# Conditioning weights ahead of most of x, two channel blocks for each quarter of x, and the later conditioning tiles moved behind the convolution

## The chip, the cores and the metric

The kernel runs on all 8 cores of one Trainium2 chip. Each core computes one of the 8 sequences of the batch from its own x and c and from the same parameters; the cores do not talk to each other. The metric is the device time of the slowest core, in microseconds (us). A profile shows one execution on the slowest of its cores, here core 0.

## The reference

```python
for layer in range(2):
    shift, scale, gate = split(silu(c) @ ada_w[layer] + ada_b[layer], 3)
    h = rms_norm(x, norm_g[layer]) * (1.0 + scale) + shift
    y = conformer_conv_mixer(h, ...) if layer == 0 else dilated_attention_mixer(h, ...)
    x = x + gate * y

def conformer_conv_mixer(h, w_in, conv_w, conv_b, ln_g, ln_b, w_out):
    val, glu_gate, z = split(h @ w_in, 3)
    u = val * sigmoid(glu_gate)
    u = causal_depthwise_conv(u, conv_w) + conv_b        # 31 taps
    u = silu(layer_norm(u, ln_g, ln_b))
    return (u * silu(z)) @ w_out
```

A sequence has 2048 positions of 1024 channels. The change is in layer 0 and in what is fetched ahead of layer 1.

## The kernel before

The five engines run five instruction streams that are written by hand, each in the order of its Python code. They meet only at counting semaphores. A `wait_ge` holds an engine, and all that stands behind it on that engine, until the count is there.

**Start.** SyncE (SP) issues the 16 tiles of x (128 positions each, 0.5 MB). GpSimd (POOL) issues the weight loads, which turn float32 into bfloat16 on the way: 1 MB is read and 0.5 MB written for a load of `ada_w` or `w0` (a block of 128 channels of val and of glu_gate). Four tiles of x make a quarter, `tg`. For a quarter ScalarE (ACT) squares and sums four tiles (`norm_square`, L750) and takes the root (`norm_root`, L757). VectorE (DVE) inverts it (L938) and scales two of the four tiles (L947), POOL the other two (L1315). TensorE (PE) turns the quarter in eight blocks (`transposes`, L460) into four banks of PSUM, from which DVE copies each block into `hT` (L988). When all eight loads of `ada_w` for shift and scale (`load_ada`, L1327) are there, `modulation` (L413) makes them into `modT` and `modA`, with which `hT_scale` of ACT (L789, blocks 0 and 4) and of DVE (L995, the other six) scales `hT` in place, a quarter at a time.

**Projection and convolution.** `ag_tile(n)` (L484) is 16 matmuls of 128x512: channel block `cc = n // 4`, quarter `r = n % 4`. ACT takes the sigmoid (L802), DVE multiplies (L1035) into `ub`, and SP writes that to memory (L366) and reads each finished block back in another layout (L381), as `READ_AT` says. `conv_tile(m)` (L501, 12 small matmuls) follows `CONV_LAG` = 9 steps behind, and needs the block that was read back and a matrix of taps. DVE makes two quarters of each pair of tap matrices (L1017), POOL the other matrix (L1350, `tap_matrix(2 * cc + 1)`). Each `wsl` slot holds one block's weights, two slots in turn. From step 32 the loop projects z (`z_tile`, L532, 8 matmuls) beside the last convolutions.

**Later tiles.** `later(k)` makes the gate of layer 0 (`k` 0 to 3: 8 matmuls at L437) and shift, scale and gate of layer 1. Its data come by `load_later` (L1303) into two slots in turn, and a load waits for the `later` two before it. Before, `later(0)` to `later(3)` stand in the convolution loop behind steps 26, 28, 34 and 38.

**Tail of layer 0.** `turn0` turns the normalised convolution (the turning loop of `TAIL` steps), beside the rest of z and, ten steps behind, the output projection (L545).

Of the kernel before, what the change touches and what calls it, by code (L numbers as in the profile page):

```python
# [8 lines left out]
ALU = mybir.AluOpType  # L9
# [72 lines left out]
CONV_LAG = 9  # L82


READ_AT = {4 * _cc + 5: _cc for _cc in range(8)}
# [14 lines left out]
LATER_A = {n: k for k, n in enumerate((26, 28, 34, 38))}  # L100
LATER_Z = {n: k + 4 for k, n in enumerate((0, 1, 4, 5, 12, 13, 16, 17))}
# [88 lines left out]
def build():  # L190
# [7 lines left out]
    w0s_in = [nc.alloc_semaphore(f"w0s_in{i}") for i in range(2)]  # L198
# [77 lines left out]
    wsl = [ar.alloc([8, 256], BF16) for _ in range(2)]  # L276
    ub = ar.alloc([16, 128], BF16)
# [77 lines left out]
    def sp_program(e):  # L355
        e.dma_start(out=vecs[:, :], in_=vecs_d).then_inc(sem["vecs_in"], 16)
        e.dma_start(out=cT[:, :], in_=cT_d).then_inc(sem["cT_in"], 16)
        for tt in range(NT):
            e.dma_start(out=xs[:, tt, :], in_=x_c[rem(tt)]).then_inc(xy_moved[tt], 16)

        e.dma_start(out=cbias, in_=cbias_d.broadcast_to([128, D])).then_inc(sem["cbias_in"], 16)
        for n in range(34):
            cc, r = divmod(n, 4)
            if n < 32:
                e.wait_ge(sem["u"], n + 1)
                e.dma_start(out=u_d[cc, 4 * r:4 * r + 4].rearrange("q c i -> c q i"), in_=ub[:, 4 * r:4 * r + 4, :]  # L366
                            ).then_inc(u_moved[r], 16)
# [6 lines left out]
            if cb is not None:  # L374
# [4 lines left out]
                for k in range(4):  # L379
                    e.wait_ge(u_moved[k], 16 * (cb + 1))  # L380
# [19 lines left out]
    def pe_program(e):  # L400
# [40 lines left out]
        def transposes(l, tg, xnb, blocks=range(8)):  # L441
# [9 lines left out]
            for c in blocks:  # L451
                pb = 4 + c % 4 if l == 0 else (6 if tg == 3 else 2) + c % 2
                if l == 0:
                    take(pb, "hT_raw", 8 * tg + c + 1)
                else:
                    take(pb, ("hT_act", "hT_dve")[c % 2], (8, 24)[c % 2] + 4 * tg + c // 2 + 1)
# [9 lines left out]
        for tg in range(4):  # L466
            transposes(0, tg, xn0[tg % 2])
# [81 lines left out]
        for n in range(32 + CONV_LAG):  # L549
            if n < 32:  # L550
                ag_tile(n)
            else:
                z_tile(n - 32)
            if 0 <= n - CONV_LAG < 32:
                conv_tile(n - CONV_LAG)
            if n in LATER_A:
                later(LATER_A[n], 6 + LATER_A[n] % 2)
        for n in range(CONV_LAG, Z_PRE):
            if n == Z_ROW:
                rows_turn()  # L560
            z_tile(n)
        for n in range(TAIL):
# [179 lines left out]
    def act_program(e):  # L742
# [812 lines left out]
```

## Time and profile before

| | |
|---|---|
| median of 3 runs | 1205.16 us (1204.75 to 1205.84) |
| the profiled execution | 1204.05 us |
| its span, core 0 | 1202.3 us (the other cores 1193.2 to 1201.0) |
| PE busy | 1088.5 us, 91% of the span |
| DVE, ACT, POOL busy | 69%, 62%, 22% |
| chain that ended last | PE 82%, DMA 6%, ACT 4%, issue 4% |

PE is the engine that works nearly all of the time, so the table is read for where it does not: PE's busy tenths in 40 slices of 30 us are 1, 2, 7, 9, 9, 9, 8, 4, 9 and then 9 almost throughout. Slices 1 to 3 are the start and slice 8 is 210 to 240 us.

### The profile page before, as it was taken

How to read it: one execution, taken by the hardware profiler on the slowest of the kernel's cores; microseconds unless marked ns; L12 is line 12 of the kernel's file. 1: busy time of each engine (PE TensorE's matmuls, PEld its weight loads, DVE VectorE, ACT ScalarE, POOL GpSimd, SP SyncE). 2: the span in 40 equal slices, each digit the busy share in tenths (PEclk: the TensorE clock that was granted, in tenths of full speed). 3: DMA queues.
4: the chain of work that ended last, by engine and by line, in shares of the span. 5: the costliest groups of instructions: out<-in, count | busy, mean ns of one | idle time of the engine just before them, and what ended most of it. 6: DMA issues, size and time to landing. Idle time of an engine off the chain costs nothing.

```text
span 1202.3 us, 28856 instructions; the slowest of 8 cores (1193.2 to 1202.3 us)
## 1 busy us (share of the span) xinstructions
PE 1088.5 (91%) x9479; PEld 672.6 (56%) x9633; DVE 831.5 (69%) x1386; ACT 744.7 (62%) x1600; POOL 262.8 (22%) x291
## 2 busy tenths in 40 slices
PE   1279998499998999999999999999999999999798
PEld 1244554256663566657666567566566666666543
DVE  2445776483797667767867867867867877776686
ACT  4231111145574487887887887887887887887810
POOL 2303334210224312112212112211211121211100
PEclk9789999799999999999999999999999999999899
DMA  9936696455401813113212221231230230320633
GB/s 236 212 56 122 124 147 122 75 80 97 71 1 25 139 23 59 37 28 58 38 27 40 49 34 29 41 54 28 37 58 14 51 58 2 63 37 10 159 123 158
DMA packets 66238, 84.86 MB, mean 71 GB/s; under 512 B 37296, under 2 KB 42032, under 8 KB 66096
## 3 DMA queue, kind: packets, MB, share of 16 engines
q0 software_dynamic: 22032, 48.87, 25.6%
q1 hardware_dynamic: 44064, 34.14, 10.0%
q8 instruction: 84, 1.38, 0.5%
q14 instruction: 58, 0.48, 0.1%
HBM read 115.60 MB, written 16.25 MB: 110 GB/s over the span
## 4 chain that ended last, share of the span: by engine, by line
PE 82%; DMA 6%; ACT 4%; issue 4%; DVE 2%; POOL 2%; DVEq 0%; SPq 0%; another core or an unknown queue 0%; ACTq 0%; POOLq 0%
PE bank L629 35%; PE bank L484 9%; PE bank L616 8%; PE bank L664 6%; PE bank L532 5%; DMA arena<-ada_w 5%; PE bank L698 4%; PE bank L545 3%; PE bank L690 3%; PE bank L681 2%; PE bank L501 2%; ACT arena L894 2%; DMA xs<-x 1%; POOL arena L1315 1%; ACT L894 1%
## 5 line engine op out<-in xcount | busy, mean ns | idle before, releaser
L629 PE MATMUL bank<-hT,arena 128*128 128x512 bf16 x2001 | 474.2, 379 | 3.3 <-ACT arena L846 0.5
L629 PEld LDWEIGHTS bank<-hT,arena 128*128 128x128 bf16 x2048 | 192.5, 98 | 186.5 <-issue 1.2
L894 ACT ACTIVATE arena<-bank,arena 128x256 bf16<-128x256 f32 (+1 forms) x768 | 277.1, 425 | 18.1 <-PE bank L664 16.8
L1175 DVE SCALAR_TENSOR_TENSOR arena<-bank,gq,arena 128x512 bf16<-128x512 f32 x192 | 208.4, 1127 | 85.0 <-ACT arena L849 84.2
L1421 POOL TENSOR_TENSOR arena<-arena 128x512 bf16<-128x512 bf16 x96 | 99.6, 1040 | 491.3 <-DVE arena L1199 491.3
L664 PE MATMUL bank<-arena 128*128 128x256 bf16 (+1 forms) x768 | 118.9, 250 | 19.3 <-ACT arena L869 12.1
L616 PE MATMUL bank<-arena,hT 128*128 128x128 bf16 x2048 | 124.7, 219 | 0.0
L616 PEld LDWEIGHTS bank<-arena,hT 128*128 128x128 bf16 x2048 | 119.9, 106 | 3.1 <-issue 2.0
L484 PE MATMUL bank<-hT,arena 128*128 128x512 bf16 x497 | 114.5, 386 | 6.8 <-DVE hT L995 3.4
L1227 DVE TENSOR_TENSOR arena<-arena 128x512 bf16<-128x512 bf16 x176 | 83.7, 476 | 51.1 <-ACT arena L894 50.1
L846 ACT ACTIVATE arena<-bank,epsb 128x512 f32<-128x512 f32 x96 | 66.2, 689 | 77.6 <-remote 46.7
L664 PEld LDWEIGHTS bank<-arena 128*128 128x128 bf16 x768 | 64.4, 98 | 54.7 <-issue 6.5
L802 ACT ACTIVATE arena<-bank 128x512 f32<-128x512 f32 x32 | 19.1, 598 | 108.7 <-PE bank L484 98.1
L484 PEld LDWEIGHTS bank<-hT,arena 128*128 128x128 bf16 x512 | 49.9, 99 | 63.5 <-issue 10.5
L869 ACT ACTIVATE arena<-bank 128x512 bf16<-128x512 f32 x96 | 57.4, 598 | 23.9 <-PE bank L629 22.5
L690 PE MATMUL bank<-arena 128*128 128x128 bf16 (+1 forms) x512 | 71.1, 242 | 0.1
L849 ACT ACTIVATE arena<-arena 128x512 f32<-128x512 f32 x96 | 60.6, 631 | 8.8
L1199 DVE CAST arena<-bank 128x512 bf16<-128x512 f32 x96 | 65.9, 687 | 0.0
L1375 POOL DMA_DIRECT2D arena<-w x80 | 43.8, 550 | 83.8 <-PE bank L629 64.5
L532 PE MATMUL bank<-hT,arena 128*128 128x512 bf16 x245 | 58.2, 383 | 1.9 <-DVE arena L1035 1.3
L460 PE MATMUL bank<-cstb,arena 128*128 128x128 bf16 x128 | 13.9, 306 | 50.2 <-POOL arena L1315 50.2
L545 PE MATMUL bank<-arena 128*128 128x512 bf16 x245 | 58.1, 379 | 0.6
(119 smaller groups left out, 1499.0 us busy)
## 6 DMA issues: line engine op xcount, KB each, us to landing
arena<-w POOLq DMA_DIRECT2D x80, 256.0 KB, 5.4
arena<-ada_w POOLq DMA_DIRECT2D x24, 512.0 KB, 9.0
xs<-x SPq DMA_DIRECT2D x16, 512.0 KB, 18.5
y<-xs SPq DMA_DIRECT2D x16, 512.0 KB, 2.6
arena<-w POOLq DMA_DIRECT2D x8, 512.0 KB, 10.0
conv_in<-arena SPq DMA_DIRECT2D x32, 128.0 KB, 5.8
arena<-conv_in SPq DMA_DIRECT2D x8, 512.0 KB, 5.8
arena<-wo POOLq DMA_DIRECT2D x16, 256.0 KB, 9.0
```

Source lines behind the costliest of these rows:

```text
L484: mm = e.matmul(banks[b][:, :], lhsT=wsl[cc % 2][:, dc, 128 * half:128 * half + 128], rhs=hT[:, dc, r * 512:(r + 1) * 512], start=(dc == 0 ...
L532: mm = e.matmul(banks[n % 4][:, :], lhsT=zsl0[cc][:, dc, :], rhs=hT[:, dc, t4 * 512:(t4 + 1) * 512], start=(dc == 0), stop=(dc == 7))
L545: mm = e.matmul(banks[pb][:, :], lhsT=gt(t4, kc)[:, tt % 4 * 128:tt % 4 * 128 + 128], rhs=wo0s[:, kc, (n % 2) * 512:(n % 2 + 1) * 512], st ...
L616: mm = e.matmul(banks[b][:, blk * 128:(blk + 1) * 128], lhsT=hT[:, dc, 512 * r + first:512 * r + last:by], rhs=w[:, dc, :], start=(dc == 0 ...
L629: mm = e.matmul(banks[b][:, :], lhsT=w[:, dc, :], rhs=hT[:, dc, r * 512:(r + 1) * 512], start=(dc == 0), stop=(dc == 7))
L664: mm = e.matmul(out, lhsT=keys[:, o:o + 128], rhs=queries, start=True, stop=True)
L690: mm = e.matmul(out, lhsT=Vt[g][:, kb, 64 * h:64 * h + 128], rhs=p_, start=False, stop=False, skip_group_check=True)
L846: e.activation(out=sdt[:, :], in_=banks[NORM_BANK[it]][:, :], func=AF.Ln, scale=1.0 / 64, bias=epsb[:, 0:1]).then_inc(sem["ln_q"], 1)
L894: x = e.activation(out=dst[:, off:off + ncol], in_=banks[4 + a % 2][:, off:off + ncol], func=AF.Exp, scale=rk)
L1175: a = e.scalar_tensor_tensor(out=dst.rearrange("p (j i) -> p j i", j=4), in0=banks[ITEM_BANK[it]][:, :].rearrange("p (i j) -> p j i", j=4) ...
L1227: e.tensor_tensor(out=pt, in0=pt, in1=em[:, None, :].broadcast_to([128, 2, 256]), op=ALU.mult).then_inc(sem["pmask"], 1)
L1421: e.tensor_tensor(out=dst, in0=src, in1=src, op=ALU.mult).then_inc(sem["ksq"], 1)
```

## The change

- SP sends four tiles of x, waits until all of the first `ada_w` is in, and then sends the other twelve. POOL issues the eight `ada_w` loads first of all, then `w0` of blocks 0 and 1.
- `AG_ORDER`: the first eight projection tiles are blocks 0 and 1 for quarter 0, then for quarter 1, and so on. The norm, the turn and the scaling of quarters 1 to 3 stand between these tiles; for them DVE and ACT scale straight out of PSUM, without the copy.
- A third `wsl` slot, in the space of two z slots, takes block 2. `CONV_LAG` is 10. The weights of blocks 5 to 7 are asked for one to three rounds of POOL's loop earlier than their place before.
- `later(0)` and `later(1)` stand in the z tiles behind the convolution, `later(2)` to `later(11)` in the turning loop, and the loads of `later(2)` onwards stand behind those of the output weights.

```diff
-CONV_LAG = 9
-READ_AT = {4 * _cc + 5: _cc for _cc in range(8)}
+CONV_LAG = 10
+AG_ORDER = [(n % 2, n // 2) if n < 8 else divmod(n, 4) for n in range(32)]
+READ_AT = {7: 0, 9: 1}
+READ_AT.update({4 * _cc + 5: _cc for _cc in range(2, 8)})
+W_SLOT = (0, 1, 2, 1, 0, 1, 0, 1)
-LATER_A = {n: k for k, n in enumerate((26, 28, 34, 38))}
-LATER_Z = {n: k + 4 for k, n in enumerate((0, 1, 4, 5, 12, 13, 16, 17))}
+LATER_A = {n: k for k, n in enumerate((12, 14))}
+LATER_Z = {n: k + 2 for k, n in enumerate((0, 1, 4, 5, 8, 9, 13, 14, 18, 19))}
...
         for tt in range(NT):
+            if tt == 4:
+                e.wait_ge(ada_in[1], 64)
             e.dma_start(out=xs[:, tt, :], in_=x_c[rem(tt)]).then_inc(xy_moved[tt], 16)
...
-        for tg in range(4):
-            transposes(0, tg, xn0[tg % 2])
+        transposes(0, 0, xn0[0])
...
                 ag_tile(n)
+                if n in (1, 3, 5):
+                    transposes(0, (n + 1) // 2, xn0[(n + 1) // 2 % 2])
...
-            if n < 3:
-                hT_scale(n + 1)
             e.wait_ge(sem["ag_mm"], n + 1)
...
             e.activation(out=sig[n % 2][:, :], in_=banks[2 + n % 2][:, :], func=AF.Sigmoid).then_inc(sem["sig"], 1)
+            if n < 3:
+                norm_stats(n + 1, xn0[(n + 1) % 2])
+            if n in (1, 3, 5):
+                hT_scale((n + 1) // 2)
...
         def load_w(cc):
-            if cc >= 2:
-                e.wait_ge(sem["ag_mm"], 4 * (cc - 1))
+            if cc == 2:
+                e.wait_ge(sem["mod_mm"], 2)
+            elif cc >= 3:
+                e.wait_ge(sem["ag_mm"], 4 * max(cc - 1, 2) if cc != 4 else 8)
...
+        for tg in range(2):
+            load_ada(tg)
         load_w(0)
+        load_w(1)
         load_taps(0)
-        for tg in range(4):
+        norm_scale(0, 0, xn0[0])
+        load_w(2)
+        load_taps(1)
+        for tg in range(1, 4):
             norm_scale(0, tg, xn0[tg % 2])
-            if tg < 2:
-                load_ada(tg)
-        load_w(1)
-        load_taps(1)
+        load_w(3)
+        load_w(4)
         for cc in range(8):
-            if cc + 2 < 8:
-                load_w(cc + 2)
+            if 1 <= cc < 4:
+                load_w(cc + 4)
             tap_matrix(2 * cc + 1)
...
-        load_later(4)
-        load_later(5)
         for kc in range(8):
             e.dma_start(out=wo0s[:, kc, :], in_=wo0_d[kc * 128:(kc + 1) * 128, :]).then_inc(sem["wo0_in"], 16)
-        for k in range(6, 12):
+        for k in range(2, 12):
             load_later(k)
```

PE's stream from its start, before: L460 are the turns, L413 the modulation, L484 the projection tiles (16 each), L501 a convolution tile.

```order
L460 MATMUL bank<-cstb,arena 128x128 x128
L413 MATMUL bank<-sc2h,arena 128x2 x128
L484 MATMUL bank<-hT,arena 128x512 x160
L501 MATMUL bank<-arena 128x128 x12
L484 MATMUL bank<-hT,arena 128x512 x16
```

The same place after, where the turns are L472, the modulation L421, the projection L495 and the convolution L512.

```order
L472 MATMUL bank<-cstb,arena 128x128 x32
L421 MATMUL bank<-sc2h,arena 128x2 x128
L495 MATMUL bank<-hT,arena 128x512 x32
L472 MATMUL bank<-cstb,arena 128x128 x32
L495 MATMUL bank<-hT,arena 128x512 x32
L472 MATMUL bank<-cstb,arena 128x128 x32
L495 MATMUL bank<-hT,arena 128x512 x32
L472 MATMUL bank<-cstb,arena 128x128 x32
L495 MATMUL bank<-hT,arena 128x512 x80
L512 MATMUL bank<-arena 128x128 x12
```

Three of the four turns moved from ahead of the projection to between its first tiles, and eleven tiles instead of ten stand ahead of the first convolution.

ACT's stream from its start, before: L750 squares, L757 is the root, L789 scales `hT`, L802 is the sigmoid.

```order
L750 ACTIVATE arena,ss<-xs 128x1024 x4
L757 ACTIVATE ss<-ss,epsb 128x4
L789 ACTIVATE hT<-hT,modT,modA 128x512 x4
L802 ACTIVATE arena<-bank 128x512
L789 ACTIVATE hT<-hT,modT,modA 128x512 x2
L802 ACTIVATE arena<-bank 128x512
```

After, the squares are L763, the root L770, the scaling L804 and the sigmoid L815; the first quarter's squares and root stand just ahead of this piece.

```order
L804 ACTIVATE hT<-hT,modT,modA 128x512 x2
L815 ACTIVATE arena<-bank 128x512
L763 ACTIVATE arena,ss<-xs 128x1024 x4
L770 ACTIVATE ss<-ss,epsb 128x4
L815 ACTIVATE arena<-bank 128x512
L763 ACTIVATE arena,ss<-xs 128x1024 x4
L770 ACTIVATE ss<-ss,epsb 128x4
L804 ACTIVATE hT<-bank,modT,modA 128x512 x2
L815 ACTIVATE arena<-bank 128x512
L763 ACTIVATE arena,ss<-xs 128x1024 x4
L770 ACTIVATE ss<-ss,epsb 128x4
L815 ACTIVATE arena<-bank 128x512
```

Roots and sigmoids now alternate, and quarter 2's squares and root stand ahead of the scaling of quarter 1.

POOL's stream in its loop over `cc` = 1 and 2, before: L1333 loads a block's weights (here those of blocks 3 and 4), L1350 is the tap matrix, L1339 loads taps, L1372 loads weights of z.

```order
L1333 DMA arena<-w 128x2048
L1350 TENSOR_TENSOR arena<-arena,cstb 128x3072
L1339 DMA arena<-taps 128x768
L1372 DMA arena<-w0z 128x1024
L1333 DMA arena<-w 128x2048
```

After, from the end of the norm: L1336 scales tiles of x, L1356 loads a block's weights, L1374 is the tap matrix, L1363 loads taps, L1400 loads weights of z.

```order
L1336 TENSOR_SCALAR arena<-xs,rs 128x1024 x6
L1356 DMA arena<-w 128x2048 x2
L1374 TENSOR_TENSOR arena<-arena,cstb 128x3072
L1363 DMA arena<-taps 128x768
L1400 DMA arena<-w0z 128x1024
L1356 DMA arena<-w 128x2048
L1374 TENSOR_TENSOR arena<-arena,cstb 128x3072
L1363 DMA arena<-taps 128x768
```

The rows alternate as before, but the load ahead of tap matrix 3 is that of block 5 and waits for 16 projection tiles, where the load of block 3 waited for 8; those of blocks 6 and 7 stand ahead of tap matrices 5 and 7 and wait for 20 and 24.

## Rows read from the trace of the kernel before

**Rows 1.** Busy time by stretch: engine busy us (instructions), clock, DMA share, GB/s.
```profile
102.60:249.60 147.00, 126.12 (x857) 70.20 (x872) 95.13 (x98) 21.46 (x35) 50.01 (x30) 0.94 0.61 110
```
**Rows 2.** Timeline of PE: start, us, operation, in brackets idle before.
```profile
71.68 8.38 PE L484 MATMUL bank<-hT,arena 128*128 128x512 bf16 x31 [3.38 <-DVE hT L995]
...
193.49 1.20 PE L437 MATMUL bank<-arena 128*128 128x256 bf16 x8 [3.04 <-DMA arena<-ada_w]
...
212.26 1.89 PE L532 MATMUL bank<-hT,arena 128*128 128x512 bf16 x7 [1.29 <-DVE arena L1035]
...
231.80 1.86 PE L437 MATMUL bank<-arena 128*128 128x256 bf16 x8 [14.59 <-DMA arena<-ada_w]
```
**Rows 3.** Chain that ended last, in order of time: start, us, what.
```profile
34.48 31.94 DMA arena<-ada_w
...
126.80 3.45 PE bank L484 x16
130.25 0.67 PE bank L501 x12
...
214.82 1.73 PE bank L532 x8
...
244.07 0.87 PE bank L437 x8
```
**Rows 4.** Timeline of ACT, start and first tiles.
```profile
18.39 1.06 ACT L750 ACTIVATE arena<-xs 128x1024 bf16<-128x1024 f32 x1 [0.92 <-DMA xs<-x]
...
19.68 1.28 ACT L757 ACT_TABLE_LOAD   x1
...
20.97 0.30 ACT L757 ACTIVATE ss<-ss,epsb 128x4 f32<-128x4 f32 x1
21.18 1.04 ACT L750 ACTIVATE arena<-xs 128x1024 bf16<-128x1024 f32 x1
...
76.69 1.28 ACT L802 ACT_TABLE_LOAD   x1 [4.75 <-PE bank L484]
77.98 0.60 ACT L802 ACTIVATE arena<-bank 128x512 f32<-128x512 f32 x1
...
102.69 0.60 ACT L802 ACTIVATE arena<-bank 128x512 f32<-128x512 f32 x1 [2.85 <-PE bank L484]
```
**Rows 5.** Timeline of DVE, POOL and PE behind the first root.
```profile
21.72 2.29 DVE L947 TENSOR_SCALAR arena<-xs,rs 128x1024 bf16<-128x1024 f32 x2 [0.18 <-DVE rs L938]
21.80 3.19 POOL L1315 TENSOR_SCALAR arena<-xs,rs 128x1024 bf16<-128x1024 f32 x2 [18.05 <-DVE rs L938]
...
25.35 3.57 PE L460 MATMUL bank<-cstb,arena 128*128 128x128 bf16 x32 [25.35 <-POOL arena L1315]
...
26.04 3.41 DVE L988 COPY hT<-bank 128x512 bf16<-128x512 bf16 x8 [2.03 <-PE bank L460]
```
**Rows 6.** DMA queues, 0 to 70 us: packets, MB, share of 16 engines (q0 POOL's, q1 SP's).
```profile
q0 software_dynamic: 1872, 5.74, 50.0%
q1 hardware_dynamic: 2736, 8.97, 43.6%
```
**Rows 7.** Timeline of POOL: loads and a tap matrix.
```profile
89.27 0.53 POOL L1333 DMA_DIRECT2D arena<-w  x1 [28.01 <-PE bank L484]
...
131.07 5.30 POOL L1350 TENSOR_TENSOR arena<-arena,cstb 128x3072 bf16<-128x3072 bf16 x1 [7.21 <-PE bank L501]
...
252.48 1.06 POOL L1303 DMA_DIRECT2D arena<-ada_w  x2 [27.83 <-DVE arena L1044]
```
**Rows 8.** Timeline of DVE: its part of a tap matrix beside POOL's.
```profile
132.38 5.61 DVE L1017 TENSOR_TENSOR arena<-arena,cstb 128x1536 bf16<-128x1536 bf16 x1
```
**Rows 9.** Issue to landing, us: w0z at 209.9; read-back L381 at 98.0, 161.5.
```profile
DMA to landing us min/median/max: 3.8/3.8/3.8
...
DMA to landing us min/median/max: 4.9/4.9/4.9
...
DMA to landing us min/median/max: 10.7/10.7/10.7
```

More of the change, by code:

```diff
@@ L76, in rem @@
     return q // 4 + 4 * (q % 4)
-CONV_LAG = 9
-READ_AT = {4 * _cc + 5: _cc for _cc in range(8)}
+CONV_LAG = 10
[3 more added lines that the diff above has]
+W_SLOT = (0, 1, 2, 1, 0, 1, 0, 1)
+W_COUNT = [W_SLOT[:cc + 1].count(W_SLOT[cc]) for cc in range(8)]
 Z_PRE, Z_ROOT, Z_ROW = 20, 14, 17
@@ L197, in build @@
     later_in = [nc.alloc_semaphore(f"later_in{i}") for i in range(2)]
-    w0s_in = [nc.alloc_semaphore(f"w0s_in{i}") for i in range(2)]
+    w0s_in = [nc.alloc_semaphore(f"w0s_in{i}") for i in range(3)]
     w0z_in = [nc.alloc_semaphore(f"w0z_in{i}") for i in range(8)]
@@ L378, in sp_program @@
                     e.wait_ge(sem["pad"], 2)
-                for k in range(4):
-                    e.wait_ge(u_moved[k], 16 * (cb + 1))
+                for k in (cb, cb + 2) if cb < 2 else range(4):
+                    e.wait_ge(u_moved[k], 16 * max(cb + 1, 2))
                 e.dma_start(out=uph[cb % 2][:, :, 2:130], in_=u_d[cb].rearrange("q (a g) i -> (q a) g i", a=8)
@@ L452, in transposes @@
                 pb = 4 + c % 4 if l == 0 else (6 if tg == 3 else 2) + c % 2
-                if l == 0:
-                    take(pb, "hT_raw", 8 * tg + c + 1)
+                if l == 0 and tg == 0:
+                    take(pb, "hT_raw", c + 1)
+                elif l == 0 and c in (0, 4):
+                    take(pb, "hT_act", 2 * tg + c // 4 + 1)
+                elif l == 0:
+                    take(pb, "hT_dve", 6 * tg + c - c // 4)
                 else:
@@ L561, in pe_program @@
             z_tile(n)
+            if n in LATER_A:
+                later(LATER_A[n], 4 + LATER_A[n] % 2)
         for n in range(TAIL):
@@ L993, in hT_scale @@
                 dst = hT[:, c, tg * 512:(tg + 1) * 512]
[L994 to L995 removed]
+                if tg == 0:
+                    e.wait_ge(sem["hT_raw"], c + 1)
+                else:
+                    e.wait_ge(sem["hT_tr"], 8 * tg + c + 1)
+                e.tensor_scalar(out=dst, in0=dst if tg == 0 else bankb[4 + c % 4][:, 0:512], scalar1=modA[:, 0, c:c + 1], scalar2=modT[:, 0, c:c + 1],
                                 op0=ALU.mult, op1=ALU.add).then_inc(sem["hT_dve"], 1)
[L998 to L1000 removed]
+        norm_rstd(0, 0, xn0[0])
+        hT_evict(0)
         for part in range(2):
@@ L1054, in dve_program @@
                         channel_stats(q, 1)
-            if n in LATER_A:
-                later(LATER_A[n], 6 + LATER_A[n] % 2)
-            k, part = divmod(n - 5, 4)
-            if n >= 5 and k < 8 and part < 2:
+            k, part = divmod(n - 6, 4)
+            if n >= 6 and k < 8 and part < 2:
                 tap_matrix(2 * k, part)
@@ L1094, in mean_rows @@
                             op=ALU.mult).then_inc(sem["diag"], 1)
+        for k in range(2):
+            later(k, 4 + k % 2)
         diagonals(0)
```

58 lines of the change are left out of this document (28 added, 30 removed).

## The prediction

> **What bounds the kernel now.** I read the busy tenths first: PE has holes at the start and around 220 us and nearly none after. Then the timeline of PE, for each hole and what ended it [rows 2]; then the chain in order of time, for the price of a tile where PE never waits [rows 3]; then the timelines of ACT, DVE and POOL in the start, since the change makes the start depend on them [rows 4, 5]. Up to the tail the path is PE's own stream. The first projection tile starts at 71.68 [rows 2]; tile 7's sigmoid starts at 102.69, so tile 7 ends at 102.6 (call that moment T) [rows 4].
>
> The stretch from T to the last convolution, 249.6, is 147.0 long [rows 1]. Its work, at 3.45 for a projection tile, 0.67 for a convolution tile, 1.73 for a z tile and 0.87 for a gate tile [rows 3], is 24 x 3.45 + 32 x 0.67 + 9 x 1.73 + 4 x 0.87 = 123.3. So PE loses 23.7 there. Named in the rows are 14.59 for the data of later(3), 3.04 for those of later(1), 1.29 for DVE's product [rows 2]. The rest is the clock behind the two long waits (L437 took 1.86 at 231.80 for a tile that costs 0.87 where PE never waits [rows 2, 3]) and a short wait for block 7's weights. All but the 1.3 hang on the late weights and loads, so 22.3 is what the change can take out.
>
> **The start, which the change remakes.** DMA work in units: POOL's queue spent 50.0% of 70 us on 5.74 MB, SP's 43.6% on 8.97 MB [rows 6], so a 1 MB load (0.52 MB written) costs 3.2 us of all 16 engines, a tile of x 1.78, taps 1.2. Before the last ada_w landed there were 16 tiles of x, cbias and 30.6 us of POOL's loads, together 60.9; it landed at 34.48 + 31.94 = 66.4 [rows 3], 5.5 beyond the sum. After, only 4 tiles of x (7.1) and 26.2 of POOL's stand ahead of it: 33.3 + 5.5 = 38.8. From that landing to the first tile it was 5.3 (71.68 - 66.4), all of it modulation and scaling that stay. Tile 0 starts at 44.1 instead of 71.7: 27.6 earlier.
>
> Then it waits for quarter 1. x goes on at 38.8 and shares the queues with blocks 0, 1 and 2 and two taps, 12.0 of work; with its own 7.1 the fourth tile lands by 57.9, I take 57.5. The last square to the end of the root took 2.88 with its table load (18.39 to 21.27) [rows 4]: root 1 at 60.5. Now the order counts. ACT must load a table (1.28) and take sigmoid 1 (0.60), to 62.4; then four squares at 1.04, the load and the root of quarter 2, 6.0 in all: 68.5. Only then do ACT and DVE reach the scaling of quarter 1, since DVE too has the norm of quarter 2 ahead of it: from root to the end of its two tiles 2.75 (21.27 to 24.01) [rows 5], six blocks at 0.43 (a copy's pace, 3.41 for eight) 2.6, and 0.3 to PE. Tile 2 starts at 74.1. PE has idled for 20 us, so I give tile 2 what tile 0 took at the low clock before, 4.9 (71.68 to 76.6, against 3.45) [rows 2, 4]: 79.0. Sigmoid 2 ends at 81.0, root 3 at 87.1 (x is long there), DVE's tiles at 89.9, product 3 at 90.5, scaling of quarter 2 and the way to PE 2.9: tile 4 at 93.4, at 4.9 again to 98.3, tile 5 to 101.7. Quarter 3 needs no norm any more, but its turn (3.57 [rows 5]) and scaling stand between tiles 5 and 6: 4.2. Tiles 6 and 7 end at **112.8 instead of 102.6: 10.2 lost**, though the start was 27.6 early. The unknown is the scaling out of PSUM, which before has no row: 0.33 a block from SBUF would be below it, a wait for POOL's two tiles of x (3.19 [rows 5]) would add at most 1 each time.
>
> At this place a rule of the Trainium skill speaks against the change. Rows first: a table load is 1.28 and the root follows at once (19.68 to 20.97) [rows 4]. "ScalarE: Activation LUTs", What ACT_TABLE_LOAD costs, puts about 1.38 us of drain beside each load. Five further loads stand on the path here; by the rule T would be 119.7, by the rows 112.8. I go by the rows.
>
> **From T on.** Work is the same: the four gate tiles move to where PE is busy (two among z tiles, two in the tail), at the same 0.87. Taken out: 22.3. Put in:
> - Tap matrices 3, 5 and 7 now stand behind loads that wait for tiles 15, 19 and 23, and convolution 6, 10 and 14 need them one tile later. POOL's load starts some 0.5 after its tile (89.27 [rows 7]; tile 3 ended at 102.6 - 4 x 3.45 = 88.8), takes 0.53 to 0.55, the matrix 5.30 [rows 7], and POOL's end to PE's start is 0.35 (24.99 to 25.35 [rows 5]): 6.7. PE has 0.67 + 3.45 = 4.12 to do [rows 3]. Wait 2.6, three times: **7.7**. No clock loss is counted: 1.29 cost none, 3.04 cost some 1.4.
> - Block 0 is read back behind tile 7 instead of in two tiles' slack. Issue is 2.3 behind the tile (98.0 against 95.7, the end of tile 5), landing 4.9 when alone and 10.7 beside loads [rows 9]; convolution 0 comes 10.35 behind T, and the loads of blocks 3 and 4 leave at T. Alone it is hidden; at 10.7 it is 2.7 late. The loads are 6.4 of work and the read some 3, so I take 9.5 and **1.5**.
> - Behind convolution 25 POOL makes the last matrix and then loads z's last weights: 0.5 + 5.3 + 0.1 + 3.8 [rows 7, 9] + 0.2 = 9.9; PE is there after three pairs of 1.73 + 0.67, 7.2. Before, the wait of 14.59 covered it: **2.7**. DVE's part of the matrix, which took 5.61 beside POOL's [rows 7, 8], 1.6 beyond the end of POOL's, delays a convolution there by less than that.
> - later(2) comes behind eight output weights (12.8 of work) that leave 2.9 behind the last convolution (252.48 [rows 7]), and the w1 loads now stand closer to the norm of layer 1: together **0.7**, between 0 and 2.5.
>
> **Sum.** 10.2 - 22.3 + 7.7 + 1.5 + 2.7 + 0.7 = +0.5. Against its own 1204.05 that is 1204.6; that execution lies 1.1 under the median, so the forecast is **1205.7**, no change that this measurement can tell (0.2%, 2.4 us).
>
> **Rivals.**
> - *The start costs less* (faster). If x's quarter 1 lands ahead of ACT, by 54, root 1 comes at 57.1 (sigmoid 0 ends at 51.0, then 6.1) and all behind it 3.4 earlier; if tiles 2 and 4 find the full clock, 2.9 more. For it: nothing in the rows says that two queues share evenly, and 7.1 of work alone would land x by 47; against: 12.0 of weights are queued first. 1199.4 with both. It decides when the fourth tile lands before 54.
> - *The three tap waits drop the clock* (slower). 2.6 is near to 3.04, which did; 3 x 1.4 = 4.2, with 1 for DVE waiting for POOL in the start: 1210.9. It decides at about 3 us of wait. Against: 1.29 dropped nothing [rows 2], and each wait here stands among tiles that keep PE busy.
> - *The drain of the table loads* (slower): five of 1.38 are 6.9, 1212.6. It is the rule named above; the rows bear against it.
> - *The early start is kept*, the quarters arriving faster than PE uses them: T at 44.1 + 8 x 3.45 + 1.5 = 73.2, 39.6 less, 1166. It would need the squares, roots and scalings of three quarters to hide behind 6.9 us of PE each; they take 13 to 19.
>
> **How the numbers follow.** Balance as summed, within 0.2%: 0.28. The cheaper start, with the read hidden: 0.34. The kept start: 0.01. Clock or port: 0.28. The drain: 0.03. Other waits behind T: 0.06. So faster 0.35, same 0.28, slower 0.37. The range runs from 1198 (cheaper start, 1.5 less for the read) to 1213 (clock, and the read's and later's upper bounds, 3 more); its own case alone gives 1203.3 to 1208.1.
>
> **What would show it.** Step by step: the first projection tile at 44 (42 to 46); tile 2 at 74 with ACT's root of quarter 2 ahead of the scaling; tile 7 ending near 113; no wait of PE for ada_w between 113 and the last convolution; three waits of 2.6 for POOL's tap matrix, 16.5 apart; one of some 1.5 for the read-back ahead of convolution 0; one of some 2.7 for z's last weights. I am wrong if tile 7 ends before 107 or after 118, or if a wait above 3 us stands in the convolutions.

## The result, and the profile after

| | before | after |
|---|---|---|
| median | 1205.5 us (1204.75 to 1206.14) | 1221.97 us (1220.76 to 1224.13) |
| after by before | | 1.0144, 95% interval 1.013 to 1.0158 |
| the profiled execution: its time, its span | 1204.05, 1202.3 (core 0) | 1222.92, 1221.4 (core 5) |
| spans of the eight cores | 1193.2 to 1202.3 | 1209.7 to 1221.4 |
| PE busy | 1088.5 us, 91% | 1110.0 us, 91% |

The change makes the kernel 1.4% slower, and 1222 lies outside the range of 1198 to 1213. The two numbers for PE's busy time cannot be set against each other: the trace of core 0 before holds 9479 of PE's 9633 matmuls. On the six cores that have all of them in both traces PE is busy for 1099.4 us in the mean before and 1107.9 after, 8.5 more with the same matmuls: a matmul at the low clock counts as busy for longer.

In some executions of any of these kernels the cores of one die show a lower granted clock and the time is up to 15% longer; the medians and ratios of the experiments are of the other executions.

Three moments cut the span: the start of tile 7's sigmoid, the start of the last convolution and the start of the first output tile. For each core they can be read from the timelines of ACT and PE.

| stretch, us | before, slowest core | after, slowest core | difference | predicted |
|---|---|---|---|---|
| start to sigmoid 7 | 102.7 | 114.6 | +11.9 | +10.2 |
| to the last convolution | 146.2 | 142.7 | -3.5 | -12.1 |
| to the first output tile | 47.7 | 56.2 | +8.5 | +2.5 |
| to the end | 905.7 | 907.9 | +2.2 | 0 |

The differences sum to +19.1, the difference of the two spans. They compare two different cores, 0 before and 5 after; in the mean of the eight cores they are +13.1, -1.9, +3.2 and +1.7, in all +16.1. The predicted column cuts the prediction's sum in the same way: of the four gate tiles that leave the convolutions (4 x 0.87), less the z tile that the longer lag puts in (1.73), 1.8 us turn up again in the third stretch, which with the 0.7 there makes 2.5.

The start first. This is PE's timeline on core 5 after the change: start, us, operation, in brackets the idle time before it and who ended it (L421 modulation, L495 projection tiles, L472 turns). It answers to [rows 2].

```profile
39.20 1.84 PE L421 MATMUL bank<-sc2h,arena 128*128 128x2 bf16 x64 [6.10 <-DMA arena<-ada_w]
...
44.12 8.39 PE L495 MATMUL bank<-hT,arena 128*128 128x512 bf16 x32 [3.08 <-DVE hT L1015]
64.10 1.86 PE L472 MATMUL bank<-cstb,arena 128*128 128x128 bf16 x16 [11.59 <-POOL arena L1336]
...
73.58 9.01 PE L495 MATMUL bank<-hT,arena 128*128 128x512 bf16 x32 [1.01 <-DVE hT L1015]
82.43 1.06 PE L472 MATMUL bank<-cstb,arena 128*128 128x128 bf16 x16
89.71 0.58 PE L472 MATMUL bank<-cstb,arena 128*128 128x128 bf16 x4 [6.22 <-ACT hT L804]
...
93.36 9.36 PE L495 MATMUL bank<-hT,arena 128*128 128x512 bf16 x32 [1.01 <-DVE hT L1015]
```

The first tile starts 27.6 us earlier than in [rows 2], and every pair of tiles then waits for the next quarter. A pair takes 9.0 and 9.4 us where two tiles at full clock take 6.9: it runs in part at the low clock, behind the time for which PE idled. Why each quarter is late stands in ACT's timeline (L763 squares, L770 the root, L815 a sigmoid, L804 the scaling), which answers to [rows 4]:

```profile
57.27 1.06 ACT L763 ACTIVATE arena<-xs 128x1024 bf16<-128x1024 f32 x1 [1.10 <-DMA xs<-x]
...
58.49 1.28 ACT L770 ACT_TABLE_LOAD   x1
59.78 0.30 ACT L770 ACTIVATE ss<-ss,epsb 128x4 f32<-128x4 f32 x1
60.10 1.28 ACT L815 ACT_TABLE_LOAD   x1
61.39 0.60 ACT L815 ACTIVATE arena<-bank 128x512 f32<-128x512 f32 x1
...
66.22 1.28 ACT L770 ACT_TABLE_LOAD   x1
67.51 0.30 ACT L770 ACTIVATE ss<-ss,epsb 128x4 f32<-128x4 f32 x1
67.71 0.76 ACT L804 ACTIVATE hT<-bank,modT,modA 128x512 bf16<-128x512 bf16 x1
...
79.28 1.28 ACT L815 ACT_TABLE_LOAD   x1 [9.20 <-PE bank L495]
...
86.69 0.30 ACT L770 ACTIVATE ss<-ss,epsb 128x4 f32<-128x4 f32 x1
```

Only the first of the roots waits for x. The scaling at 67.71 follows the root of the *next* quarter, and the root at 86.69 stands behind a sigmoid that had to wait for PE.

From tile 7 on, again PE's timeline on core 5 (L512 convolutions, L543 z tiles, L445 a gate tile). It answers to [rows 2] from 193.49 on.

```profile
123.96 3.61 PE L495 MATMUL bank<-hT,arena 128*128 128x512 bf16 x16 [2.58 <-DVE arena L1052]
128.47 0.83 PE L512 MATMUL bank<-arena 128*128 128x128 bf16 x12 [0.89 <-DMA arena<-conv_in]
...
155.91 1.34 PE L512 MATMUL bank<-arena 128*128 128x128 bf16 x12 [2.54 <-POOL arena L1374]
...
176.77 1.44 PE L512 MATMUL bank<-arena 128*128 128x128 bf16 x12 [2.54 <-POOL arena L1374]
...
197.50 1.44 PE L512 MATMUL bank<-arena 128*128 128x128 bf16 x12 [2.54 <-POOL arena L1374]
...
248.44 1.44 PE L512 MATMUL bank<-arena 128*128 128x128 bf16 x12 [2.27 <-DVE arena L1065]
...
283.37 1.87 PE L445 MATMUL bank<-arena 128*128 128x256 bf16 x8 [3.79 <-DMA arena<-ada_w]
```

The 14.59 and the 3.04 of [rows 2] are gone. In their place stand waits of 2.3 to 2.6, and behind four of them the convolution took 1.3 to 1.4 where it takes 0.83 in this view. That is the clock, as the busy time by stretch shows (stretch, its length, busy us of PE, PEld, DVE, ACT and POOL with instructions, granted clock, DMA share, GB/s):

```profile
155.90:159.90 4.00, 3.99 (x20) 2.25 (x21) 2.58 (x3) 0.00 (x0) 1.12 (x2) 0.57 0.58 61
...
160.00:176.00 16.00, 14.23 (x93) 7.38 (x91) 9.21 (x8) 2.39 (x4) 5.33 (x2) 1.00 0.68 135
176.70:180.70 4.00, 3.93 (x21) 2.30 (x21) 2.64 (x3) 0.00 (x0) 1.12 (x2) 0.59 0.65 63
```

A clock of 0.57 over 4 us is the lower of the two levels, 1.2 GHz, for most of that time. The chain has the price: the convolution and the tile behind the first wait take 1.34 and 4.62 where 0.67 and 3.45 are due.

```profile
155.91 1.34 PE bank L512 x12
157.25 4.62 PE bank L495 x16
161.87 0.67 PE bank L512 x12
162.53 3.45 PE bank L495 x16
```

That is 1.84 us lost behind a wait of 2.54, and 1.7, 1.6 and 1.8 behind the other three by the same subtraction in the chain.

### The profile page after: what moved, and what is told of

The parts are those of the page before. It is cut to its first block, busy times and chain, and to the rows that moved or that the text cites. A ratio compares the mean times of both kernels' runs of the same rounds, so it can differ in the third digit from the quotient of the medians.

```text
span 1221.4 us, 28965 instructions; the slowest of 8 cores (1209.7 to 1221.4 us)
## 1 busy us (share of the span) xinstructions
PE 1110.0 (91%) x9633; PEld 673.7 (55%) x9633; DVE 833.4 (68%) x1362; ACT 749.9 (61%) x1606; POOL 261.1 (21%) x291
## 4 chain that ended last, share of the span: by engine, by line
PE 77%; DMA 7%; ACT 5%; issue 4%; DVE 3%; POOL 3%; DVEq 0%; SPq 0%; ACTq 0%; POOLq 0%
PE bank L642 34%; PE bank L629 8%; PE bank L495 7%; PE bank L677 5%; DMA arena<-ada_w 5%; PE bank L711 4%; PE bank L703 3%; PE bank L556 3%; PE bank L543 3%; PE bank L694 2%; PE bank L595 2%; PE bank L512 2%; ACT arena L911 1%; DMA xs<-x 1%; POOL arena L1374 1%
## 5 line engine op out<-in xcount | busy, mean ns | idle before, releaser
L642 PE MATMUL bank<-hT,arena 128*128 128x512 bf16 x2048 | 484.9, 380 | 0.5 <-ACT arena L863 0.5
L495 PE MATMUL bank<-hT,arena 128*128 128x512 bf16 x512 | 123.3, 399 | 8.9 <-DVE hT L1015 6.3
L815 ACT ACTIVATE arena<-bank 128x512 f32<-128x512 f32 x32 | 19.1, 597 | 118.8 <-PE bank L495 115.2
L495 PEld LDWEIGHTS bank<-hT,arena 128*128 128x128 bf16 x512 | 51.2, 102 | 70.7 <-issue 21.5
L1052 DVE TENSOR_TENSOR arena<-bank,arena 128x512 bf16<-128x512 f32 x32 | 21.9, 687 | 71.8 <-ACT arena L815 71.8
L543 PE MATMUL bank<-hT,arena 128*128 128x512 bf16 x256 | 61.6, 389 | 0.1
```

The lines of the kernel that those rows point to most:

```text
L495: mm = e.matmul(banks[b][:, :], lhsT=wsl[W_SLOT[cc]][:, dc, 128 * half:128 * half + 128], rhs=hT[:, dc, r * 512:(r + 1) * 512], start=(dc ...
L543: mm = e.matmul(banks[n % 4][:, :], lhsT=zsl0[cc][:, dc, :], rhs=hT[:, dc, t4 * 512:(t4 + 1) * 512], start=(dc == 0), stop=(dc == 7))
L642: mm = e.matmul(banks[b][:, :], lhsT=w[:, dc, :], rhs=hT[:, dc, r * 512:(r + 1) * 512], start=(dc == 0), stop=(dc == 7))
```

## The experiments

All times are medians, each with its ratio to the kernel before on the same chip and, in brackets, the ratio's 95% interval. Chips differ a little, so differences between two of these kernels are taken from their ratios, at 1205 us for 1. Nothing is left out of the computation in any of them.

### The late half alone

The start of before, with the late modulation as the change has it: products 0 and 1 (`later(0)` and `later(1)`) stand in the z tiles.

```diff
-LATER_A = {n: k for k, n in enumerate((26, 28, 34, 38))}
-LATER_Z = {n: k + 4 for k, n in enumerate((0, 1, 4, 5, 12, 13, 16, 17))}
+LATER_A = {n: k for k, n in enumerate((12, 14))}
+LATER_Z = {n: k + 2 for k, n in enumerate((0, 1, 4, 5, 8, 9, 13, 14, 18, 19))}
```

> The kernel before with only the second half of the change: the late modulation products 0 and 1 stand behind z tiles 12 and 14, products 2 to 11 in the turning loop, their loads behind the loads of wo0; the start stays as before (all four quarters of x turned, then the projections). Theory A (the start costs, the late modulation gains): the waits for late columns in the convolution loop and the low clock behind them go, about 20 us off; two w0z waits of 1 to 2 us come back, and late product 2 waits about 3.8 us for its data at the turning loop, with 3 to 4 us of low clock behind it: 1190 to 1196 us. Theory B (the convolution loop is held by the tap matrices and the DVE anyway, and the waits for late columns only stood in front of those): no more than 5 us off, and the turning loop takes them back: 1202 to 1208 us.

Measured: 1193.59 us, 0.9901 (0.9883 to 0.9919). Theory A. PE's timeline on its slowest core, 5, has no wait for the data of a late product among the convolutions. It has one for the weights of block 7 with a slow tile behind it, which the changed kernel has not; it is there on five cores (1.7 to 3.8), and behind it the same five wait 1.1 to 4.7 for a block that is read back.

```profile
186.60 5.30 PE L484 MATMUL bank<-hT,arena 128*128 128x512 bf16 x16 [2.82 <-DMA arena<-w]
191.74 0.83 PE L501 MATMUL bank<-arena 128*128 128x128 bf16 x12
...
256.44 1.03 PE L437 MATMUL bank<-arena 128*128 128x256 bf16 x8 [1.52 <-DMA arena<-ada_w]
```

So this half of the change is worth 12 us, and the other half must cost more.

### The start alone

The changed start, with the late modulation left where it was (one step later, at 27, 29, 35 and 39, since the lag is one longer).

> The other half of the change alone: its start (ada_w first, two blocks projected for each quarter of x, three weight slots), with the late modulation left in the convolution loop, one tile later than before since the lag is one longer. Theory A (the two halves add up: the start costs what the changed kernel has over the run with the late half alone, 1222 - 1194 = 28 us): 1205 + 28 = 1233 us, 1229 to 1238. Rival (the tap waits and the waits for late data overlap, since both stand in the convolution loop, so that the start alone costs less than 28 us): 1218 to 1228 us.

Measured: 1233.10 us, 1.0236 (1.0222 to 1.025). Theory A: 0.9901 x 1.0236 = 1.0135, and the whole change measured 1.0144 (1.013 to 1.0158). The two halves hardly touch each other, and what has to be explained is the 28 us of the start.

### Tap matrices ahead of the weight loads

```diff
         for cc in range(8):
+            tap_matrix(2 * cc + 1)
             if 1 <= cc < 4:
                 load_w(cc + 4)
-            tap_matrix(2 * cc + 1)
```

> The changed kernel with POOL's tap matrices 3, 5 and 7 ahead of the loads of weight blocks 5, 6 and 7, instead of behind them. Theory A (the three waits of 2.5 us at the convolution are POOL's load issues ahead of the tap matrix, and TensorE's clock falls behind each of them on the slowest core): 3 x 2.5 = 7.6 us and 1.7 us of low clock for each fall go, 1209 to 1213 us; the granted clock stays at full between 150 and 205 us. Rival (the waits are real but the falls of the clock come from elsewhere): 7.6 us go and the falls stay, 1213 to 1216 us. Rival (the tap matrix starts when DVE frees it, whatever stands ahead): no change, 1221 us.

Measured: 1212.86 us, 1.0069 (1.0051 to 1.0088), 9 us under the changed kernel. Theory A. The three waits of 2.54 became waits of 1.11 for DVE's product, 4.3 us less, and the clock stood at full from 160 to 210 on every core. From core 0, the slowest:

```profile
159.70 3.61 PE L495 MATMUL bank<-hT,arena 128*128 128x512 bf16 x16 [1.11 <-DVE arena L1052]
...
177.47 3.61 PE L495 MATMUL bank<-hT,arena 128*128 128x512 bf16 x16 [1.11 <-DVE arena L1052]
```

The tile behind such a wait takes its normal 3.61. Neither theory had seen the 1.11, which is why the median stands near the upper edge. The stretch from sigmoid 7 to the last convolution is 7.9 us shorter in the mean of the cores (134.2 against 142.1); beyond the 4.3 of waits the remaining 3.6 us is the clock.

### Late product 2 ahead of the output weights

```diff
+        load_later(2)
         for kc in range(8):
             e.dma_start(out=wo0s[:, kc, :], ...)
-        for k in range(2, 12):
+        for k in range(3, 12):
             load_later(k)
```

> The changed kernel with the load of late product 2 ahead of the eight loads of wo0 instead of behind them. Theory A (the wait of 3.8 us in the turning loop is that load's landing behind wo0, and the clock falls with it): the 3.8 us and some 4 us of low clock go, if the load of product 3, still behind wo0, does not take the wait over: 1213 to 1218 us. Rival (product 3, issued when product 2 is done, waits in its place): the wait moves one tile on and stays 3 us or more, 1220 to 1223 us.

Measured: 1227.63 us, 1.0189 (1.0171 to 1.0208), 5 us slower than the changed kernel. Both theories missed the time; the rival had the place of the wait, product 3, and not what else it would hold up. POOL's and PE's timelines of this run, core 7:

```profile
265.53 0.53 POOL L1324 DMA_DIRECT2D arena<-ada_w  x1 [18.35 <-PE bank L445]
266.05 4.23 POOL L1411 DMA_DIRECT2D arena<-wo  x8
270.21 0.60 POOL L1324 DMA_DIRECT2D arena<-ada_w  x1
```

```profile
290.59 1.87 PE L445 MATMUL bank<-arena 128*128 128x256 bf16 x8 [6.92 <-DMA arena<-ada_w]
```

A load of a late product waits for the product two before it, whose slot it takes. Put first, it held POOL until product 0 was made, and the eight output weights with it: they left at 266.05, and on core 5 of the changed kernel, whose last convolution came 0.8 earlier, at 260.72. Product 2 was then in time, and product 3, still behind them, waited 6.92 (2.4 to 6.5 on the other cores). What I had forgotten is that a wait is paid by all that stands behind it on the engine.

### Scaling ahead of the next norm

```diff
-            if n < 3:
-                norm_stats(n + 1, xn0[(n + 1) % 2])
             if n in (1, 3, 5):
                 hT_scale((n + 1) // 2)
+            if n < 3:
+                norm_stats(n + 1, xn0[(n + 1) % 2])
```

The same on DVE, with `norm_rstd`.

> The changed kernel with the scaling of quarters 1 to 3 ahead of the square, root and reciprocal of the next quarter on ScalarE and VectorE, instead of behind them. Theory A (the scaling waits behind the next quarter's root, which alternates with a sigmoid and so with two table loads): tiles 2 and 4 begin 3 to 5 us earlier each, of which the next quarter's later root gives back a part: 1216 to 1220 us, tile 7 ends 2 to 6 us before 114.5. Rival (the norm of the next quarter is what is last, so moving it behind the scaling makes the later quarters late by as much): no change or up to 2 us slower, 1220 to 1224 us, tile 7 ends at 114 to 117 us.

Measured: 1218.00 us, 1.0105 (1.0082 to 1.0128). Theory A: sigmoid 7 starts at 109.1 in the mean of the cores, against 114.7. Of these 5.6 us some 4.7 arrive at the end; two cores now wait 1.3 and 5.0 for the read-back of block 0.

### Three orders at once, and tap matrix 1 alone

The first of these kernels has scaling and tap matrices as above. In both of them tap matrix 1 stands ahead of two weight loads instead of in the first round of the loop behind them:

```diff
+        tap_matrix(1)
         load_w(3)
         load_w(4)
```

> The changed kernel with three orders turned round together: scaling ahead of the next quarter's norm on ScalarE and VectorE, POOL's tap matrices 3, 5, 7 ahead of the loads of weight blocks 5, 6, 7, and tap matrix 1 ahead of the loads of blocks 3 and 4. Theory A (the three costs lie one behind the other and add up): 1222 - 8 - 4 - 2.6 to 4 (the wait of tile 10 for the product, and the low clock behind it) = 1206 to 1209 us. Rival (tap matrix 1 earlier only brings up the read-back of block 0, which is due then): 1209 to 1212 us. In both it stays behind the run with the late half alone by 12 to 17 us: the serial start itself.

Measured: 1212.46 us, 1.0065 (1.0048 to 1.0082), just above both. The gain of the scaling is gone again. PE's timeline on core 7, the slowest, says where, and the 1.44 for a convolution tile that takes 0.83 at full clock says at which clock:

```profile
127.50 1.44 PE L512 MATMUL bank<-arena 128*128 128x128 bf16 x12 [7.36 <-DMA arena<-conv_in]
```

To see whether it was tap matrix 1, it alone was moved in the changed kernel.

> The changed kernel with one order turned round: POOL's tap matrix 1 ahead of the loads of weight blocks 3 and 4. Theory A (the two waits beside each other hide one another: while TensorE stands 2.6 us for the product behind VectorE's slowed tap matrix, the read-back of block 0 lands, and POOL, busy with its own tap matrix, keeps the loads of taps and gate weights off the read-back): the wait of 2.6 us at tile 10 goes, VectorE's tap matrix is back from 7.1 to 1.8 us, and the wait for the read-back grows from 0.9 us or less to 3 to 7 us on the slower cores: 1221 to 1227 us. Rival (the 2.6 us are simply gained): 1217 to 1220 us.

Measured: 1224.62 us, 1.0173 (1.0155 to 1.0191), some 3 us slower than the changed kernel, though the two intervals still touch. Theory A. The wait of 2.58 at tile 10 is gone on all eight cores, and the read-back is waited for 3.8 to 6.9 us. In the changed kernel DVE's and POOL's tap matrices met, and together they held the next loads back (core 5):

```profile
116.00 7.10 DVE L1036 TENSOR_TENSOR arena<-arena,cstb 128x1536 bf16<-128x1536 bf16 x1
```

```profile
116.14 5.34 POOL L1374 TENSOR_TENSOR arena<-arena,cstb 128x3072 bf16<-128x3072 bf16 x1
123.65 0.60 POOL L1363 DMA_DIRECT2D arena<-taps  x1 [2.17 <-DVE arena L1036]
```

With tap matrix 1 early, DVE's part takes 1.75 us, and POOL sends the taps and z's weights some 5 us earlier, on top of the read-back (core 7):

```profile
118.88 0.53 POOL L1363 DMA_DIRECT2D arena<-taps  x1 [2.12 <-PE bank L495]
119.39 0.55 POOL L1402 DMA_DIRECT2D arena<-w0z  x1
```

A POOL that was free earlier thus cost PE a longer wait: 2.6 us of one kind had hidden more of another.

### Scaling and tap matrices without tap matrix 1

> The changed kernel with the tap matrices ahead of the weight loads and the scaling ahead of the next quarter's norm, but tap matrix 1 where it is in the changed kernel. Theory A (in the run with all three orders turned round, the early tap matrix 1 let POOL issue the taps and the gate weights some 8 us earlier, onto the block read-back, whose wait of 4 to 7.5 us ate what the scaling had given): the read-back wait is small again, the tile that waits for the product keeps its 2.6 us, and the two gains add: 1222 - 8 - 4 = 1210 us, 1208 to 1211. Rival (any earlier start is eaten by the read-back, whoever causes it): 1213 to 1215 us.

Measured: 1207.78 us, 1.002 (1.0005 to 1.0035), a shade under theory A's range and in line with its sum: the 9.0 and 4.7 of the two single changes off 1222 give 1208.3. The read-back wait is below 1 us on five cores, 1.6 on one and 4.5 on two.

### The last quarter's norm earlier

```diff
-            if n < 3:
-                norm_stats(n + 1, xn0[(n + 1) % 2])
+            for tg in {0: (1,), 1: (2, 3)}.get(n, ()):
+                norm_stats(tg, xn0[tg % 2])
```

> As the run before, and the squares, root and reciprocal of the last quarter follow those of the third at once, ahead of the sigmoid of tile 2, instead of behind it. Theory A (the start is one chain of ScalarE and VectorE: the last root stands behind a tile's sigmoid, not behind x): tile 4 begins some 4 us earlier and tile 7 ends at 104 to 106 us, 1206 us, 1204 to 1208. Rival (x is not in, or the third quarter's scaling is what is last): tile 7 stays at 108 to 110 us, no change from the run before.

Measured: 1205.13 us, 0.9999 (0.9986 to 1.0012). Theory A. Sigmoid 7 starts at 106.1 in the mean, which is still 4.5 us later than before; no run here takes that rest apart. ACT's timeline shows the two quarters' norms in a row, with one table load for two roots instead of a load each way:

```profile
71.04 1.28 ACT L770 ACT_TABLE_LOAD   x1
72.34 0.30 ACT L770 ACTIVATE ss<-ss,epsb 128x4 f32<-128x4 f32 x1
...
76.89 0.30 ACT L770 ACTIVATE ss<-ss,epsb 128x4 f32<-128x4 f32 x1
77.20 1.28 ACT L815 ACT_TABLE_LOAD   x1
```

### Late loads two blocks later, and the late products spread

Both on the start of before, with the late half. First, only the loads of products 0 and 1 move, from behind tap matrices 9 and 11 to behind z's weights 6 and 7.

> The late half alone, with the loads of late products 0 and 1 issued two blocks later (behind w0z 6 and 7, where nothing of the convolution loop's own loads is behind them). Theory A (block 7's weights came 2.8 us late because 512 KB of late columns went onto the queue ahead of them, and the clock fell behind the wait, 1.7 us): the wait at the last block goes, 1188 to 1191 us. Rival (block 7's weights are late by the read-back and the taps, not by the late columns): 1193 to 1195 us.

Measured: 1190.50 us, 0.9883 (0.9864 to 0.9903), which in time cannot be told from the late half alone (its interval reaches from 0.9883 to 0.9919). The trace can tell: the wait for block 7's weights is gone on six cores and 0.5 and 2.0 on the other two, the wait for the read-back behind it is gone on all, and the stretch from sigmoid 7 to the last convolution is 122.8 us in the mean instead of 127.3. Of the 4.5 us 1.4 went to the next wait, for late product 2 (2.65 on the slowest core).

Then products 0 and 1 go behind convolutions 29 and 31, and 2 and 3 into z tiles 16 and 18, so that no load waits ahead of the output weights:

```diff
-LATER_A = {n: k for k, n in enumerate((12, 14))}
+LATER_A = {n: k for k, n in enumerate((38, 40))}
+LATER_B = {n: k + 2 for k, n in enumerate((16, 18))}
...
+        load_later(2)
+        load_later(3)
         e.wait_ge(sem["conv_mm"], 32)
```

> As the run before, and late products 0 and 1 behind convolution tiles 29 and 31, so that the loads of 2 and 3 go ahead of wo0's eight loads without waiting; products 2 and 3 in z tiles 16 and 18, 4 to 11 in the turning loop. Theory A (the wait of 1.5 us at the turning loop is the landing behind wo0 and goes when the load is ahead of it): 1.5 to 3 us under the run before, 1186 to 1189 us. Rival (the data of product 1 or 3 are not in by then and TensorE waits in the convolution or at the z tiles instead): as the run before or up to 4 us slower.

Measured: **1188.88 us, 0.9875** (0.9856 to 0.9893), the lowest time of all, though its interval overlaps those of the two kernels it is built on. The gate tiles start without a wait, and the stretch behind the last convolution is 50.3 us on every core, where it was 52.9 in the mean:

```profile
220.27 1.04 PE L438 MATMUL bank<-arena 128*128 128x256 bf16 x8
...
240.62 1.04 PE L438 MATMUL bank<-arena 128*128 128x256 bf16 x8
```

### All orders of the changed kernel mended

The last-quarter kernel, with tap matrix 1 early, block 4 loaded a block later, and the late products spread as just shown.

> The changed kernel with all its orders mended: as the run before, tap matrix 1 ahead of weight blocks 3 and 4, block 4 loaded a block later, late products 0 and 1 behind the convolution tiles 29 and 31 with their loads behind w0z 6 and 7, products 2 and 3 in z tiles 16 and 18 with their loads ahead of wo0. Theory A (nothing of the change's gain is lost but by order): 1206 - 2.6 (the tile that waits for the product) - 4 to 8 (late product 2 and the low clock) = 1197 to 1200 us, faster than before by about 0.5%, and still behind the late half on the old start (1190). Rival (the read-back of block 0 becomes the next wait at the start): 1201 to 1207 us.

Measured: 1202.82 us, 0.9976 (0.9965 to 0.9987). The rival: the read-back is waited for 1.1 to 5.1 us, 3.27 on the slowest core. The changed start, with all these orders mended, is at last 0.24% faster than before, and still 12 us behind the old start with the same late half. Between the two profiled executions the mean stretches below put 5.0 us into the start and 11.5 into the convolutions, and take 1.5 off behind them. Of the 11.5 the z tile that the longer lag puts in is 1.7, the three waits of 1.11 are 3.3 and the read-back 2.9 in the mean.

### The stretches side by side

Means over the eight cores, in us, by the same three moments as above.

| kernel | to sigmoid 7 | to the last convolution | to the first output tile | to the end |
|---|---|---|---|---|
| before | 101.6 | 144.0 | 47.7 | 905.1 |
| after | 114.7 | 142.1 | 50.9 | 906.8 |
| late half alone | 101.5 | 127.3 | 51.6 | 906.8 |
| start alone | 115.0 | 159.3 | 46.8 | 905.0 |
| taps first | 114.1 | 134.2 | 52.5 | 906.5 |
| scaling first | 109.1 | 142.9 | 51.4 | 907.4 |
| taps and scaling | 108.6 | 135.0 | 50.3 | 906.5 |
| and the last norm | 106.1 | 133.4 | 52.3 | 906.5 |
| all mended | 106.3 | 135.3 | 48.6 | 907.5 |
| late products spread | 101.3 | 123.8 | 50.3 | 907.3 |

The start costs 13.4 in its own stretch and 15.3 in the one behind it, 1.7 of it the further z tile. The late half gives 16.7 there; 3.5 of that is the four gate tiles (4 x 0.87), which turn up again among the 3.9 of the next stretch. It pays 1.7 at the end, and 1.4 to 2.4 in every row that has the late half; a wait of 1.2 to 1.5 for DVE at an output tile, which the trace before has on no core, is part of it, and the rest is open.

## Why the prediction was wrong, step by step

**The start** was close: the measured values against those predicted are tile 0 at 44.1 (44.1), the end of root 1 at 60.1 (60.5), of root 2 at 67.8 (68.5), tile 2 at 73.6 (74.1), the end of root 3 at 87.0 (87.1), tile 4 at 93.4 (93.4), sigmoid 7 at 114.6 (112.8 for the end of tile 7). The 1.7 us that are missing lie in the last two pairs: tiles 4 and 5 took 9.4 at the clock they had, where I gave them 4.9 and 3.4, and the turn and scaling between tiles 5 and 6 took 4.7, not 4.2. The scaling run shows the mechanism, 5.6 us for an order alone.

The drain rival fell here. "ScalarE: Activation LUTs", What ACT_TABLE_LOAD costs, in the Trainium skill would put a drain beside each load; the trace does not agree, since the root or sigmoid starts 0.01 behind the end of each of these loads (58.49 and 1.28, then 59.78), and a load for which ACT did not have to wait starts within 0.1 of the end of what stood before it.

**The waits taken out** were right in kind: no wait for the data of a late product remains among the convolutions. Their size is smaller in the mean than on the core that was read. By the prediction's own subtraction, up to the start of the last convolution, the eight cores lose 21.4 us before, 20.1 without the 1.3 for DVE, where core 0 gave 22.3. With their loads two blocks later the late products on the old start leave a stretch of 122.8, 21.2 under before; 3.5 of that is gate tiles that moved, so 17.7 was taken out.

**"No clock loss is counted" is the step that failed.** The three waits came as computed, 2.54 for 2.6, three times. What they do to the clock I had read off two waits of [rows 2], 1.29 and 3.04, and placed 2.6 on the side of the shorter one; "it decides at about 3 us of wait" was wrong. On core 5 the clock fell behind each of the waits of 2.54 and the one of 2.27, at 1.6 to 1.8 us each, 7.1 us in all by subtraction (the last section counts the other cores): the stretch is 142.7, its work 120.9 and its waits 14.7. The rival had the mechanism and 4.2 us for it, at 1.4 a fall; even the wait of 3.04 had cost more than that, since from 193.49 to 199.66 PE took 6.2 us for a gate tile and a projection tile that are due 4.3. The taps-first run confirms it from the other side, 3.6 us beyond the waits removed.

**The tail's 0.7 was the other term far out of size, on the slowest core.** Late product 2 was to come about in time behind eight output weights that I put at 12.8 us of work. Its load left at 264.88 and took 18.25 to land; PE waited 3.79, and from 282 to 290 the clock was 0.57: in the chain the gate tile, the turn and the z tile behind the wait took 6.25 where the next three took 3.27, 3.0 us more. These are 6.8 us for 0.7. The other cores waited 1.6 at the most and the clock stayed up, so that in the mean this stretch is 50.9, 0.7 above the forecast: which core is the slowest was decided here. The spread run, whose loads go ahead of the output weights, has no such wait on any core. These rows of after show the load and the clock, from the chain and from the busy time by stretch:

```profile
264.88 18.25 DMA arena<-ada_w
```

```profile
282.00:290.00 8.00, 6.63 (x33) 4.06 (x34) 1.02 (x2) 1.06 (x2) 0.53 (x1) 0.57 0.53 94
```

**A wait was missing from the list.** On every core tile 10 waited 2.58 for DVE's product, because DVE's tap matrix met POOL's. I had used [rows 8] as the length of such a meeting in another place and not asked where else the two would meet once tap matrix 1 stands right behind the loads of blocks 3 and 4. At 7.10 the row is 5.34, POOL's whole instruction, and the 1.75 that DVE needs alone (1.76 left over). "SBUF — State Buffer", Who interferes with whom, in the Trainium skill calls the port pair that the two share an exclusive lock, which blocks the other engine fully. The trace agrees in the sum, 5.34 and 1.75 one behind the other; by the recorded starts it was DVE that came first (116.00 and 116.14), and DVE that waited.

**The read-back and z's weights** came out smaller: 0.89 for 1.5 and nothing for 2.7 (1.1 and 0.7 on two other cores). They stood behind other waits, the 2.58 at tile 10 and the 2.27 for DVE. That 2.27 is the delay by DVE's part of the last tap matrix, 5.66 beside POOL's here, which I had put at less than 1.6. In the tap-matrix-1 run, without the 2.58 ahead of it and with taps and z's weights on top of it, the read-back is waited for 3.8 to 6.9 us, well beyond the 2.7 that I had as its upper end.

In sum on core 5: 1.7 in the start, 7.1 of clock and 1.5 more of waits in the convolutions, 6.0 in the tail and 2.2 behind it are 18.5 of the 18.6 us between +19.1 and +0.5. More than half of it is clock: 7.1 and 3.0. In the mean of the cores the same four differences are 2.9, 10.2, 0.7 and 1.7, so the convolutions are the step that failed on all of them.

## What to carry to other kernels

Start the first tile when the last can follow: a start 27.6 us earlier gave a tile 7 that ended 12 us later, because each quarter's root, sigmoid and scaling stood in one queue; two changes of that order alone gave 8.6 of 13.1 us back. Price a wait of PE together with the clock behind it: in the changed kernel 2.3 to 2.5 us cost some 1.7 more in 27 of 32 cases, and 1.3 nothing. Before an order is mended, ask what the wait there now hides, and what a load moved forward will itself wait for.

## What the runs showed of the hardware

The same wait did not do the same on each core. All eight cores of the changed kernel waited 2.54 us three times, at the same convolutions. On core 0 the clock stayed at full behind the first two and fell behind the third, as the busy time by stretch of core 0 shows (4 us behind each wait, columns as above):

```profile
155.00:159.00 4.00, 3.95 (x28) 2.12 (x27) 2.18 (x3) 0.00 (x0) 1.08 (x2) 1.00 0.71 113
174.00:178.00 4.00, 3.95 (x29) 2.12 (x28) 2.37 (x3) 0.00 (x0) 1.12 (x2) 1.00 0.37 29
193.00:197.00 4.00, 3.78 (x19) 1.90 (x21) 2.56 (x3) 0.00 (x0) 3.65 (x3) 0.58 0.49 64
```

I took the granted clock of the 4 us behind every wait of this kind, on all eight cores:

| wait | kernel | clock below 0.7 behind it |
|---|---|---|
| 1.11, product | taps first | 0 of 24 |
| 1.30, z's first convolutions | after | 0 of 8 |
| 2.27, DVE, late z tiles | after | 8 of 8 |
| 2.54, tap matrix | after | 19 of 24 |
| 2.58, product at tile 10 | after | 3 of 8 |
| 3.8 to 7.5, read-back | tap matrix 1 early, in both kernels | 16 of 16 |

So the length alone does not decide between 2.2 and 2.6 us: in the changed kernel the shortest of the three kinds fell each time and the longest least often. The kind does not decide either. The same wait of 2.27 was followed by a clock below 0.7 on 5 of 8 cores in the taps-first kernel and on 1 of 8 in the last-quarter kernel, and in the kernel with all orders mended two read-back waits of 2.9 and 3.4 left the clock at full. Counted over all fourteen traces and all cores, between sigmoid 7 and the first output tile, the clock fell so behind

| wait, us | clock below 0.7 behind it |
|---|---|
| 1.2 to 1.75 | 0 of 158 |
| 1.75 to 2.25 | 4 of 18 |
| 2.25 to 2.30 | 58 of 73 |
| 2.30 to 2.53 | 3 of 4 |
| 2.53 to 2.56 | 92 of 120 |
| 2.56 to 2.66 | 23 of 60 |
| 2.66 to 3.5 | 17 of 19 |
| above 3.5 | 50 of 50 |

For a sum this means that a wait of 2.3 to 2.6 us among tiles has a price of its own plus a likely 1.7, and one under 1.75 has not. What decides between two cores with the same wait no run here shows.
